# Dense experts' first products during the choice of experts, with a smaller second top-16 and bfloat16 one-hots

## The chip, the cores and the metric

One NeuronCore of a Trainium2 chip runs the whole program once. The metric is the time of one execution in microseconds, measured on the device; of several runs the median counts. Before the change three runs took 4050.58, 4060.43 and 4060.46 us, median 4060.43.

## The reference

A decoder step of two layers with width 1024, for a prompt of 512 tokens and 8 single tokens. Each layer mixes the tokens (attention and a recurrent branch, or a short convolution) and then runs `peer`, a mixture of 128 x 128 = 16384 experts of one neuron each. All of this kernel that matters here lies in `peer`:

```python
q = (xb @ w_q).reshape(blk, PEER_HEADS, 2, PEER_KDIM // 2)
s = jnp.einsum('thcd,hcnd->thcn', q, sub_keys)          # 8 heads, 2 halves, 128 keys
s1, i1 = lax.top_k(s[:, :, 0], 16); s2, i2 = lax.top_k(s[:, :, 1], 16)
cand = s1[..., :, None] + s2[..., None, :]              # 16 x 16 per head
sc, ci = lax.top_k(cand.reshape(blk, 8, 256), 16)
eidx = take(i1, ci // 16) * 128 + take(i2, ci % 16)
coef = softmax(sc) * gelu(einsum('td,thkd->thk', xb, u_tab[eidx]))
y = einsum('thk,thkd->td', coef, v_tab[eidx])
```

## The kernel before, in words

Tokens lie in tiles of 128: four prompt tiles and one of the 8 single tokens. `peer(l)` runs once per layer, in two stages.

**The choice.** TensorE makes the queries (lines 796, 808) and the scores (817); ScalarE copies them out of PSUM in the same order. VectorE chooses for the single tokens and then for the four tiles in turn (`tile(1)` to `tile(4)`): `choose` (1491) finds the top 16 of each key half in three rounds of MAX8, FIND_INDEX8 and MATCH_REPLACE8 on 128 columns, adds the 256 candidates per head (1524), repeats the search on them (1530), and reads the indices i1 and i2 at the places found, by one-hots of 2048 columns (1552 to 1556). Before these one-hots it signals `top_scores_ready`; ScalarE's `exps(k)` (1131) answers with the softmax's exponentials, and `gates` (1559) at the end of the tile waits for them. Then `chosen` lets TensorE turn the indices (`turn`, 821). During tiles 3 and 4 VectorE also makes 16 groups of one-hots each (`onehots`, 1575, two buffers), from which TensorE builds the gate matrix G of the first 32 chunks (`gates`, 828, line 835), which ScalarE copies to SBUF (1145).

Between the first and the second tile VectorE takes dot products of the single tokens' gathered rows (1633), and TensorE later adds up their values (874, "decode").

**The loop.** Prompt tiles 0 and 1 are done densely: the 16384 experts in 128 chunks of 128, in four ranges of 32. For a chunk SyncE loads 512 KB of u and of v (504, 507), TensorE makes the first product (`first`, 894), ScalarE its GELU (1182), VectorE multiplies by G (1686), TensorE makes the second product (`second`, 903), which adds up in four PSUM banks over all chunks. During a range, one-hots and gates for the range after it are made. Prompt tiles 2 and 3 are done by gathers: GpSimd fetches rows of u or v for 128 tokens at a time (551), four gathers of 512 KB per chunk into a ring of two groups of four, and VectorE takes dots (1698, ranges 0 and 2) or sums (1706, ranges 1 and 3).

Every engine works its own instructions strictly in program order, and semaphores tie them. So what an engine waits for holds up all that stands behind it. ScalarE's order around the change is `queries`, `scores(2)`, `exps(2)`, `turn(0)`, 16 x `gates`, `scores(3)`, `exps(3)`, `turn(1)`, 16 x `gates`, `exps(4)`; TensorE's is queries, decode, `scores`, `turn(0)`, 16 x `gates`, `scores`, `turn(1)`, 16 x `gates`, and then the loop.

Of the kernel before, what the change touches and what calls it, by code (L numbers as in the profile page):

```python
# [26 lines left out]
P = 128  # L27
D = 1024
# [47 lines left out]
DG = 2 * DK // GRP  # L76

# [14 lines left out]
def shape_constants():  # L92
# [27 lines left out]
    return {"c_oh": oh, "c_ohd": ohd, "c_ident": ident, "c_sel": sel, "c_rep": rep, "c_small": small}  # L120
# [78 lines left out]
def program(nc, ins, outs, ctx):  # L199
# [20 lines left out]
    AREA = 36860  # L220
# [75 lines left out]
    cand = at(25600, PH, 256)  # L296
# [4 lines left out]
    hif = at(28160, SEL)  # L301
    lof = at(28288, SEL)
    e1f = at(28416, SEL)
    e2f = at(28544, 2, SEL)
    e2s = at(28808, SEL)
    gsum = at(28800, PH)
    scd = area[0:DP, 24576:24576 + 2 * NKEY].rearrange("p (c n) -> p c n", c=2)
    pqd = at(35820, 2, PH, DP)
# [8 lines left out]
    e2o0 = [halves(8192 + i * OT * P // 2, OT // 2, P, 2) for i in range(2)]  # L317
    e1o0 = [halves(8192 + 1024 + i * 384, 3, OT // 2, CH, 2) for i in range(2)]
    hit0 = [halves(off, OT // 2, CH, 2) for off in (8192 + 1792, 10240)]
    pairs0 = area[:, 8192 + 1920:8192 + 2048].bitcast(BF16).rearrange("p (a b) -> p a b", b=2)  # L320

    eB = area[:, 29000:29000 + 640].bitcast(BF16).rearrange("p (a b) -> p a b", a=5)
    cfT = at(29000 + 640, P)
    eix = area[:, 29768:29768 + GT * SEL].bitcast(I32).rearrange("p (a b) -> p a b", a=GT)
    gt = at(30024, GT, SEL)
    dots = at(30280, SEL)
    coef = at(30408, SEL)
    d16 = at(30536, GBODY)
    ixs = area[:, 30552:30568].bitcast(I32)
    dex = at(30568, 2 * DK)  # L330
    dix = area[:, 30584:30592].bitcast(I32)
    ddot = at(30592, PH)
    dcf = at(30600, PH)
    dw = at(30608, PH, DEC)
# [10 lines left out]
    ring = [at(30700 + i * D, D) for i in range(6)] + [hn[:, i, :] for i in range(2)]  # L345
    xrep = gain[:, :]

# [72 lines left out]
    first_done = sem("first_done")  # L420
    gelu_done = sem("gelu_done")
# [18 lines left out]
    A_PEER = 2 * (TILES + 1) + PH + 1 + HC // 4 * (2 * TILES - 1) + DT + 2  # L440
# [9 lines left out]
    def _(sp):  # L450
        for c, v in (("c_ident", ident[:, :]), ("c_sel", selb[:, :, :]), ("c_rep", rep[:, :]),
                     ("c_small", small[:, :]), ("prm", prm[:, :])):
            sp.dma_start(v, ins[c]).then_inc(consts, 16)
# [39 lines left out]
        def tables(l):  # L493

            sp.wait_ge(mixer_steps, 5 + l)
            sp.wait_ge(outputs_stored, 16 * (7 + l))
            sp.wait_ge(scalar_dmas, 16 * (8 + 2 * l))
            for j in range(4):
                sp.dma_start(wqs[j], ins[f"wq{l}"][j]).then_inc(wq_landed, 16)
            sp.wait_ge(scores_ready, (l + 1) * (TILES + 1))  # L500
            with sp.Fori(0, NCH // CB) as j:
                for c in range(CB):
                    wait_apart(sp, go, first_done, j * CB + (l * NCH + c + 1))
                    sp.dma_start(us[c], ins[f"peer_ut{l}"][bass.ds(j * (CB * P) + c * P, P), :, :])\
                        .then_inc(u_landed[c], 16)
                    wait_apart(sp, go, second_done, j * CB + (l * NCH + c + 1))
                    sp.dma_start(vs[c % 2], ins[f"peer_v{l}"][bass.ds(j * (CB * P) + c * P, P), :])\
                        .then_inc(v_landed[c % 2], 16)
# [77 lines left out]
    def _(pe):  # L586
# [64 lines left out]
        pe.wait_ge(consts, 16 * 9)  # L651
# [133 lines left out]
        def peer(l, norm):  # L785
# [52 lines left out]

            last_queries()
# [26 lines left out]
            pe.sem_inc(queried, 1)  # L866

# [12 lines left out]
            scores(0, q1)  # L880
            turn(0)
            pe.wait_ge(dve_bank_free, nv[0])
            for n in range(CH // 2):
                gates(l * NCH + n, n, e2o0, e1o0)
            scores(1, q2)
            turn(1)
            for n in range(CH // 2, CH):
                gates(l * NCH + n, n, e2o0, e1o0)
            def first(n, c):

                wait_apart(pe, go, gelu_done, n + 1)
                wait_apart(pe, go, u_landed[c], (n - c) * 4 + 16)
# [18 lines left out]
            first(l * NCH, 0)  # L911
# [10 lines left out]
            for r in range(RANGES):  # L922
# [22 lines left out]
    def _(act):  # L945
# [158 lines left out]
        def peer(l, norm):  # L1104
# [42 lines left out]

            last_queries()
# [34 lines left out]

            for r in range(RANGES):
                with act.Fori(0, CH // CB) as j:
                    for c in range(CB):
                        n = j * CB + (l * NCH + r * CH + c)
                        gelu(n, c)
                        if r < RANGES - 1:
                            gates(n + CH, c, G[(r + 1) % 2], j * (CB * OT) + c * OT)  # L1190
# [32 lines left out]
    def _(dve):  # L1223
# [47 lines left out]
        dve.wait_ge(consts, 16 * 9)  # L1271
# [219 lines left out]
        def choose(r, nh, sc, wait_places, beside=()):  # L1491
# [31 lines left out]
            for h in range(nh):  # L1523
                dve.tensor_tensor(cand[0:r, h, :].rearrange("p (a b) -> p a b", a=TOPK),
                                  v16[0:r, 2 * h, :].unsqueeze(2).broadcast_to([r, TOPK, TOPK]),
                                  v16[0:r, 2 * h + 1, :].unsqueeze(1).broadcast_to([r, TOPK, TOPK]), ALU.add)\
                    .then_inc(dve_steps, 1)
            step.n += nh + 1
            dve.wait_ge(dve_steps, step.n)
            top16(nh, lambda h: cand[0:r, h, :], lambda h: s16[0:r, h, :],  # L1530
# [315 lines left out]
```

## Time and profile before

| | |
|---|---|
| median of three runs | 4060.43 us |
| the profiled execution | 4035.06 us, its span 4033.2 us |
| mean granted TensorE clock | 0.912 of full speed |
| TensorE, VectorE, ScalarE, GpSimd busy | 80%, 69%, 10%, 38% of the span |
| DMA | 1020.92 MB, mean 253 GB/s |
| the choice, layer 0 and layer 1 | 807 to 1089 us, 2575 to 2855 us |
| the loop, layer 0 and layer 1 | 1089 to about 2250 us, 2855 to about 4015 us |

A line of a busy-time view gives a stretch of the span, its length, then for TensorE's products, its weight loads, VectorE, ScalarE and GpSimd the busy us and in brackets the instructions, then the TensorE clock that was granted (1.0 is 2.4 GHz, 0.5 is 1.2 GHz), the busy share of the 16 DMA engines and GB/s. A line of the groups gives the source line, engine, operation, what is written from what, shapes and count; then busy us in all, the mean ns of one, and the idle time before. In a timeline, square brackets hold the idle time before an instruction and what ended it. PE is TensorE, DVE VectorE, ACT ScalarE, POOL GpSimd, SP SyncE; a q behind the name is that engine's sequencer.

### The profile page before, as it was taken

To read this page: it belongs to the slowest core of one execution; us is meant where nothing else is said; L and a number is where in the kernel's file an instruction comes from. 1 tells how busy PE (TensorE), PEld (TensorE's weight loads), DVE (VectorE), ACT (ScalarE), POOL (GpSimd) and SP (SyncE) were. 2 spreads that over 40 slices of the span, in tenths; PEclk is the share of its full clock that TensorE was granted. 3 is DMA by queue.
4 is the path that set the end of the run, shared out by engine and by line. 5 is a ranking of instruction groups with operands and counts; after the bars stand their busy time and mean duration, and the time that the engine had idled before them with its cause. 6 is when DMAs were issued, how large, how long until landed. Compare 5 with 4: busy or idle time off the path is not lost.

```text
span 4033.2 us, 54466 instructions
## 1 busy us (share of the span) xinstructions
PE 3233.8 (80%) x17422; PEld 2050.1 (51%) x17422; DVE 2778.2 (69%) x5784; ACT 405.4 (10%) x955; POOL 1540.1 (38%) x1447
## 2 busy tenths in 40 slices
PE   7948895893398888898888899972688898988876
PEld 3622123592255555555555684852455565555543
DVE  3887645299876777777666321699777787777656
ACT  1111111111011000000000100111011000000000
POOL 1446640011054555555454100020255555555543
PEclk9969896996599999999999899985899999999998
DMA  4689873222099999999999427120499999999997
GB/s 146 224 268 324 293 260 63 85 84 68 4 364 338 336 355 359 348 352 348 337 344 347 164 84 121 43 84 27 158 351 344 346 361 344 350 364 348 355 333 298
DMA packets 299036, 1020.92 MB, mean 253 GB/s; under 512 B 57789, under 2 KB 58213, under 8 KB 295726
## 3 DMA queue, kind: packets, MB, share of 16 engines
q0 software_dynamic: 188928, 687.95, 47.0%
q1 hardware_dynamic: 84784, 323.80, 21.4%
q10 hardware_dynamic: 25214, 7.72, 2.0%
q8 instruction: 66, 1.08, 0.1%
q14 instruction: 44, 0.36, 0.0%
HBM read 1013.64 MB, written 5.72 MB: 253 GB/s over the span
## 4 chain that ended last, share of the span: by engine, by line
DVE 36%; DMA 24%; PE 19%; issue 10%; POOL 8%; DVEq 1%; ACT 1%; POOLq 0%; SPq 0%; ACTq 0%
DVE area L1698 7%; POOL area L551 6%; DMA area<-peer_v_in,area 6%; DMA hn<-peer_u_in,area 5%; DMA area<-peer_u_in,area 5%; DVE hn L1706 5%; DVE xs L1706 5%; DMA hn<-peer_v_in,area 5%; PE ps L633 4%; PE ps L645 4%; PE ps L718 3%; DMA area<-cache_k_in,area 3%; PE ps L796 3%; DVE hn L1698 2%; DVE area L1591 2%
## 5 line engine op out<-in xcount | busy, mean ns | idle before, releaser
L903 PE MATMUL ps<-area 128*128 128x512 f32 x2048 | 988.4, 628 | 66.5 <-DVE area L1686 66.2
L894 PE MATMUL ps<-hT,area 128*128 128x256 f32 x4096 | 950.2, 386 | 104.2 <-DMA area<-peer_ut_in 103.8
L894 PEld LDWEIGHTS ps<-hT,area 128*128 128x128 f32 x4096 | 782.6, 193 | 353.0 <-issue 254.3
L551 POOL DMA_INDIRECT area<-peer_u_in,area x396 | 443.4, 1120 | 1165.3 <-DVEq L1708 741.7
L551 POOL DMA_INDIRECT area<-peer_v_in,area x396 | 423.4, 1069 | 627.8 <-DVEq L1708 430.1
L903 PEld LDWEIGHTS ps<-area 128*128 128x128 f32 x2048 | 388.8, 199 | 480.9 <-issue 479.5
L1698 DVE CUSTOM_DVE_ANT_0 area<-area,hn 128x1024 f32<-128x1024 f32 x384 | 450.6, 1223 | 209.2 <-DMA hn<-peer_u_in,area 109.7
L835 PE MATMUL ps<-area 128*128 128x32 bf16 x6144 | 196.4, 180 | 315.8 <-DVE area L1591 314.9
L1706 DVE SCALAR_TENSOR_TENSOR xs<-area,xs 128x1024 f32<-128x1024 f32 x192 | 246.7, 1285 | 223.3 <-DMA area<-peer_v_in,area 141.7
L835 PEld LDWEIGHTS ps<-area 128*128 128x128 bf16 x6144 | 182.8, 99 | 373.9 <-issue 362.2
L633 PE MATMUL ps<-area,hT 128*128 128x512 f32 (+1 forms) x560 | 249.9, 607 | 43.2 <-DVEq L1488 36.9
L1145 ACT COPY area<-ps 128x256 f32 (+1 forms) x256 | 95.4, 373 | 1753.7 <-PE ps L835 1746.1
L1706 DVE SCALAR_TENSOR_TENSOR hn<-area,hn 128x1024 f32<-128x1024 f32 x192 | 246.7, 1285 | 6.9
L535 POOL DMA_INDIRECT area<-cache_k_in,area x128 | 155.4, 1214 | 210.8 <-DVE area L1318 178.2
L1686 DVE TENSOR_TENSOR area<-area 128x256 f32<-128x256 f32 x256 | 108.9, 425 | 183.2 <-DVE hn L1706 49.3
L1326 DVE TENSOR_TENSOR area<-area,hn 128x1024 f32<-128x1024 f32 x128 | 156.6, 1224 | 105.5 <-DMA area<-cache_k_in,area 61.1
L645 PE MATMUL ps<-hT,area 128*128 128x260 f32 x1024 | 226.4, 383 | 2.6 <-PE ps L645 1.8
L645 PEld LDWEIGHTS ps<-hT,area 128*128 128x128 f32 x1024 | 193.9, 190 | 35.2 <-issue 5.3
L718 PE MATMUL ps<-area 128*8 128x512 f32 x412 | 199.6, 627 | 0.2 <-DMA area<-cache_v_in,area 0.2
L633 PEld LDWEIGHTS ps<-area,hT 128*128 128x128 f32 (+1 forms) x560 | 96.7, 175 | 195.0 <-issue 151.8
L551 POOL DMA_INDIRECT hn<-peer_u_in,area x132 | 172.9, 1310 | 40.3 <-issue 40.3
L1591 DVE TENSOR_TENSOR area<-area 128x256 bf16<-128x256 bf16 x768 | 179.0, 289 | 0.0
(252 smaller groups left out, 3174.3 us busy)
## 6 DMA issues: line engine op xcount, KB each, us to landing
area<-peer_ut_in SPq DMA_DIRECT2D x256, 512.0 KB
area<-peer_v_in SPq DMA_DIRECT2D x256, 512.0 KB
area<-wq_in SPq DMA_DIRECT2D x8, 2048.0 KB, 19.2
area<-w_in_c_in SPq DMA_DIRECT2D x6, 2048.0 KB, 8.0
area<-w_in_a_in SPq DMA_DIRECT2D x5, 2048.0 KB, 11.0
area<-peer_u_in,area POOLq DMA_INDIRECT x396
area<-peer_v_in,area POOLq DMA_INDIRECT x396
area<-w_out_a_in SPq DMA_DIRECT2D x2, 2048.0 KB, 10.4
```

Source lines behind the costliest of these rows:

```text
L535: pool.indirect_dma_start(slots[n % len(slots)].rearrange("p a c -> p (a c)"), None, ins[cache], bass.IndirectOffsetOnAxis(ap=pgi[:, n:n + ...
L551: pool.indirect_dma_start(ring[r], None, ins[what + str(l)], bass.IndirectOffsetOnAxis(ap=idx[:, i:i + 1], axis=0)).then_inc(rows_landed[h ...
L633: m = pe.matmul(b[0:rows(t), :], lhs[:, k, cols(t)], w[:, k, :], start=(k == 0), stop=(k == KD - 1))
L645: m = pe.matmul(b[:, 0:HALF], w[:, k, c * P:(c + 1) * P], hT[:, k, half * HALF:(half + 1) * HALF], start=(k == 0), stop=(k == KD - 1))
L718: m = pe.matmul(o[0:8, :], s[:, b_, j * SUB + i, :], vpages[g % len(vpages)][:, i, :], start=False, stop=(j == NG - 1 and i == SUB - 1), s ...
L835: m = pe.matmul(ps[6 + c % 2][:, i * CH:(i + 1) * CH], e2[c % 2][:, i // 2, :, i % 2], e1[c % 2][:, part, i // 2, :, i % 2], start=(part = ...
L894: m = pe.matmul(ps[c % 2][:, 0:DT * P], us[c][:, k, :], hT[:, k, 0:DT * P], start=(k == 0), stop=(k == KD - 1))
L903: m = pe.matmul(ps[2 + 2 * t + h][:, :], cT[:, c % 2, t * P:(t + 1) * P], vs[c % 2][:, h * 512:(h + 1) * 512], start=False, stop=False, sk ...
L1326: dve.tensor_tensor(kp, kp, qb[:, n // NG:n // NG + 1, :].broadcast_to([P, SUB, AW]), ALU.mult)\
L1591: m = dve.tensor_tensor(e1[c % 2][:, part], hit[c % 2], tokens(2 + part, CH), ALU.mult)
L1698: m = dve.tensor_tensor_reduce(row, row, hn[:, t, :], 1.0, 0.0, ALU.mult, ALU.add, d16[:, q:q + 1])
L1706: step(dve.scalar_tensor_tensor(acc[i % 2], row, d16[:, q:q + 1], acc[i % 2], ALU.mult, ALU.add))
```

## The change

**The second top-16** looks at 112 candidates per head and not 256: a pair of ranks (a, b) can only be among the best 16 if (a+1)(b+1) is at most 16, and 1 x 16, 3 x 8 and 12 x 4 pairs cover these. **The one-hots** become bfloat16: a place is compared with the first places of the 16 rows (for i1, by running differences) and with the 16 columns (for i2), multiplied by the indices, and added up in a halving tree in place of a reduction.

**The first product of 28 of the 128 chunks** moves from the loop into the choice, with its GELU: 8 behind the queries, 4 behind the third tile's scores, 12 between the first 16 gates, 4 behind the fourth tile's scores, on TensorE and on ScalarE. Their u chunks come through two buffers of 512 KB (the part of `hn` for the single tokens, and `gain`), and the results lie in the second half of G. In the loop one VectorE product of 128 x 7168 multiplies all 28 by G, and the first 28 chunks have gates, second product, one-hots and dots left. In the later chunks SyncE asks for u two chunks earlier, ahead of v. A constant of 256 KB more is loaded at the start.

The core of the diff (SyncE, TensorE, ScalarE, VectorE in this order):

```diff
+AHEAD = 28
+UCHUNKS = (NCH - AHEAD) // CB
...
+CAND = ((0, 1, 16), (1, 3, 8), (4, 12, 4))
+NCAND = sum(na * nb for _, na, nb in CAND)
...
+    acts = G[1][:, 0:AHEAD, :]
+    uahead = [hn[:, TILES, :].rearrange("p (k c) -> p k c", k=KD), gain[:, :].rearrange("p (k c) -> p k c", k=KD)]
...
+            for n in range(AHEAD):
+                if n == 0:
+                    sp.wait_ge(dec_rows_spread, l + 1)
+                elif n == 1:
+                    sp.wait_ge(dots_ready, l * (GT + 1) + 1)
+                else:
+                    sp.wait_ge(gelu_done, l * NCH + n + 1)
+                sp.dma_start(uahead[n % 2], table_u[n * P:(n + 1) * P, :, :]).then_inc(ahead_landed[n % 2], 16)
...
             sp.wait_ge(scores_ready, (l + 1) * (TILES + 1))
-            with sp.Fori(0, NCH // CB) as j:
+            for n in range(2):
+                v_chunk(n * P, n, l * NCH + n + 1)
+            sp.wait_ge(gates_in_psum, l * NCH + CH + 2)
+            for n in range(AHEAD, AHEAD + 2):
+                u_chunk(n * P, n % CB, l * NCH + n + 1)
+            for n in range(2, AHEAD):
+                v_chunk(n * P, n % CB, l * NCH + n + 1)
+            with sp.Fori(0, UCHUNKS - 1) as j:
...
+                    n = AHEAD + c
+                    u_chunk(j * (CB * P) + (n + 2) * P, (c + 2) % CB, j * CB + (l * NCH + n + 3))
+                    v_chunk(j * (CB * P) + n * P, c, j * CB + (l * NCH + n + 1))
...
+            def ahead(count):
+                for n in range(begun[0], begun[0] + count):
+                    pe.wait_ge(ahead_landed[n % 2], 16 * (l * AHEAD // 2 + n // 2 + 1))
+                    b = abank()
+                    for k in range(KD):
+                        m = pe.matmul(b[:, 0:DT * P], uahead[n % 2][:, k, :], hT[:, k, 0:DT * P],
+                                      start=(k == 0), stop=(k == KD - 1))
+                    m.then_inc(act_bank_full, 1)
+                begun[0] += count
...
             q2 = queries(2)
             pe.wait_ge(act_bank_full, na[0])
             pe.sem_inc(queried, 1)
+            ahead(8)
             pe.wait_ge(dec_coefs_ready, l + 1)
...
             scores(0, q1)
+            ahead(4)
             turn(0)
...
             for n in range(CH // 2):
                 gates(l * NCH + n, n, e2o0, e1o0)
+                if n % 4:
+                    ahead(1)
             scores(1, q2)
+            ahead(4)
             turn(1)
...
-            first(l * NCH, 0)
+            pe.sem_inc(first_done, AHEAD)
+            pe.wait_ge(coefs_ready, l * NCH + AHEAD + 2)
...
+            def second_ahead(n):
...
+                        m = pe.matmul(ps[2 + 2 * t + h][:, :], G[0][:, n, t * P:(t + 1) * P],
+                                      vs[n % 2][:, h * 512:(h + 1) * 512], start=False, stop=False, skip_group_check=True)
+                m.then_inc(second_done, 1)
...
+            for n in range(AHEAD):
+                if n == AHEAD - 1:
+                    first(l * NCH + AHEAD, 0)
+                gates(l * NCH + n + CH, n % CB, e2oh, e1oh)
+                second_ahead(n)
...
+            def ahead(count):
+                for n in range(begun[0], begun[0] + count):
+                    b = take()
+                    step(act.activation(acts[:, n, :], b[:, 0:DT * P], ACT.Gelu_apprx_tanh))
+                    act.sem_inc(act_bank_free, 1)
+                    act.sem_inc(gelu_done, 1)
+                begun[0] += count
...
             queries(1)
+            ahead(8)
             scores(2)
+            ahead(4)
             exps(2, P, PH)
             turn(0)
             for n in range(CH // 2):
                 gates(l * NCH + n, n, G[0], n * OT)
+                if n % 4:
+                    ahead(1)
             scores(3)
+            ahead(4)
             exps(3, P, PH)
             turn(1)
             for n in range(CH // 2, CH):
...
+            for a0, na, nb in CAND:
+                dve.tensor_tensor(cand[0:r, 0:nh, place:place + na * nb].rearrange("p h (a b) -> p h a b", a=na),
+                                  vv[:, :, 0, a0:a0 + na].unsqueeze(3).broadcast_to([r, nh, na, nb]),
+                                  vv[:, :, 1, 0:nb].unsqueeze(2).broadcast_to([r, nh, na, nb]), ALU.add)\
                     .then_inc(dve_steps, 1)
-            step.n += nh + 1
+                place += na * nb
+            step.n += len(CAND) + 1
...
+            dve.tensor_tensor(hot[0][0:r, 0:nh], by_head(pfb).unsqueeze(2).broadcast_to(shape),
+                              places[0:r, 0, :, :].unsqueeze(1).broadcast_to(shape), ALU.is_ge).then_inc(dve_steps, 1)
...
+            dve.tensor_tensor(hot[0][0:r, 0:nh], hot[0][0:r, 0:nh], i1b[0:r, 0:nh, :].unsqueeze(3).broadcast_to(shape),
+                              ALU.mult).then_inc(dve_steps, 1)
...
+            step(dve.tensor_tensor(hot[1][0:r, 0:nh], by_head(lob).unsqueeze(2).broadcast_to(shape),
+                                   places[0:r, 1, :, :].unsqueeze(1).broadcast_to(shape), ALU.is_equal))
+            step(dve.tensor_tensor(hot[1][0:r, 0:nh], hot[1][0:r, 0:nh],
+                                   i2b[0:r, 0:nh, :].unsqueeze(3).broadcast_to(shape), ALU.mult))
+            for j in (1, 2, 4):
+                for half in range(2):
+                    v = hot[half][0:r, 0:nh]
+                    dve.tensor_tensor(v[:, :, 0:TOPK:2 * j, :], v[:, :, 0:TOPK:2 * j, :], v[:, :, j:TOPK:2 * j, :], ALU.add)\
...
+            for half, dst in enumerate((e1f, e2s)):
+                v = hot[half][0:r, 0:nh]
+                dve.tensor_tensor(by_head(dst), v[:, :, 0, :], v[:, :, 8, :], ALU.add).then_inc(dve_steps, 1)
...
+                if r == 0:
+                    dve.wait_ge(gelu_done, l * NCH + AHEAD + 2)
+                def chunks(j, made=False):
...
+                        if not made:
+                            wait_apart(dve, go, gelu_done, n + 3)
...
+                if r == 0:
+                    step(dve.tensor_tensor(G[0][:, 0:AHEAD, :], G[0][:, 0:AHEAD, :], acts, ALU.mult))
+                    dve.sem_inc(coefs_ready, AHEAD)
+                    with dve.Fori(0, AHEAD // CB) as j:
+                        chunks(j, made=True)
+                    chunks(CH // CB - 1)
+                else:
+                    with dve.Fori(0, CH // CB) as j:
+                        chunks(j)
```

## Rows read from the trace of the kernel before

**Rows 1.** Busy time by stretch: engines' us (instructions), TensorE clock, DMA share, GB/s.

```profile
1009.00:1089.00 80.00, 13.88 (x388) 12.27 (x389) 77.78 (x307) 6.91 (x19) 0.00 (x0) 0.50 0.00 1
...
1100.00:1388.00 288.00, 254.06 (x1544) 166.84 (x1542) 212.26 (x461) 32.29 (x73) 153.71 (x142) 0.98 0.91 338
...
1965.00:2245.00 280.00, 231.68 (x728) 142.72 (x728) 173.56 (x163) 12.80 (x31) 135.07 (x137) 0.94 0.93 346
...
2775.00:2855.00 80.00, 13.77 (x387) 12.12 (x387) 78.03 (x308) 6.91 (x19) 0.00 (x0) 0.50 0.00 1
```

**Rows 2.** The same view of line 1686 alone: its runs (x), one a chunk.

```profile
1100.00:1388.00 288.00, 13.98 (x33) 0.98 0.91 338
...
2866.00:3159.00 293.00, 13.61 (x32) 0.98 0.90 331
```

**Rows 3.** VectorE's groups of instructions by shape (busy us, mean ns | idle before).

```profile
L1503 DVE FIND_INDEX8 area<-area 128x8 uint32<-128x256 f32 x64 | 25.5, 420 | 0.0
...
L1503 DVE FIND_INDEX8 area<-area 128x8 uint32<-128x128 f32 x128 | 33.9, 289 | 0.0
...
L1524 DVE TENSOR_TENSOR area<-area 128x256 f32<-128x256 f32 x64 | 22.1, 421 | 0.0
...
L1552 DVE TENSOR_TENSOR area<-area,small 128x2048 f32<-128x2048 f32 x16 | 36.7, 2297 | 0.6
...
L1586 DVE TENSOR_TENSOR area<-area 128x1024 bf16<-128x1024 bf16 x256 | 175.5, 685 | 0.0
...
L1591 DVE TENSOR_TENSOR area<-area 128x256 bf16<-128x256 bf16 x768 | 179.0, 289 | 0.0
```

**Rows 4.** Timeline of TensorE in the choice, layer 0 (start, us, what [idle before]).

```profile
902.32 10.46 PE L874 MATMUL ps<-area 128*8 128x512 f32 x24 [0.41 <-PE ps L796]
...
916.52 3.81 PE L817 MATMUL ps<-area 128*128 128x128 f32 x32 [0.30 <-PE ps L874]
...
929.72 0.90 PE L825 MATMUL ps<-ident,area 128*128 128x128 f32 x3 [9.39 <-DVEq L1643]
...
936.29 0.80 PE L835 MATMUL ps<-area 128*128 128x32 bf16 x24 [5.66 <-DVE area L1591]
...
939.10 0.80 PE L835 MATMUL ps<-area 128*128 128x32 bf16 x24 [2.01 <-DVE area L1591]
```

**Rows 5.** Timeline of VectorE, layer 0.

```profile
875.59 0.17 DVE L1638 TENSOR_TENSOR area<-area 128x8 f32<-128x8 f32 x1 [3.00 <-ACT area L1165]
...
928.44 0.29 DVE L1557 SCALAR_TENSOR_TENSOR area<-area 128x128 f32<-128x128 f32 x1
...
1100.55 0.42 DVE L1686 TENSOR_TENSOR area<-area 128x256 f32<-128x256 f32 x1 [11.91 <-ACT area L1182]
```

**Rows 6.** Timeline of TensorE in the loop, layer 0.

```profile
1110.87 3.68 PE L903 MATMUL ps<-area 128*128 128x512 f32 x8
...
1114.39 3.62 PE L894 MATMUL ps<-hT,area 128*128 128x256 f32 x16
```

**Rows 7.** DMA issues by line (transfers, KB each, median us to landing).

```profile
area<-cache_k_in,area POOLq DMA_INDIRECT x128, 5.5
```

**Rows 8.** Timeline of SyncE's queue: the first of five table transfers.

```profile
997.06 0.35 SPq L504 DMA_DIRECT2D area<-peer_ut_in  x1
```

**Rows 9.** Busy time in half a us (columns of rows 1): DMA's first bytes.

```profile
998.00:998.50 0.50, 0.00 (x0) 0.00 (x0) 0.50 (x1) 0.00 (x0) 0.00 (x0) 1.00 0.60 139
```

**Rows 10.** Timeline of ScalarE in the choice, layer 0.

```profile
921.05 1.28 ACT L1133 ACT_TABLE_LOAD   x1
...
922.35 0.31 ACT L1133 ACTIVATE area<-area 128x128 f32<-128x128 f32 x1
```

**Rows 11.** Chain of waits in the loop (start, us, what).

```profile
1135.81 4.68 DVE area L1698 x8
```

**Rows 12.** Who waited for whom (us in total, times, longest).

```profile
DVE area L1686 <- PE ps L903: 14.6, 24, 1.1
```

**Rows 13.** Busy time in the attention stage (columns of rows 1).

```profile
360.00:380.00 20.00, 14.50 (x37) 3.42 (x36) 17.00 (x29) 3.57 (x12) 15.62 (x13) 0.91 0.90 294
```

More of the change, by code:

```diff
@@ L76 @@
 DG = 2 * DK // GRP
+AHEAD = 28
+UCHUNKS = (NCH - AHEAD) // CB
+CAND = ((0, 1, 16), (1, 3, 8), (4, 12, 4))
+NCAND = sum(na * nb for _, na, nb in CAND)
+assert all((a + 1) * (nb + 1) > TOPK for a0, na, nb in CAND for a in range(a0, a0 + na))
+PLACES = [0] + [16 + 8 * a for a in range(3)] + [40 + 4 * a for a in range(12)]
 PRM = dict(conv_w=0, conv_b=16, ba=20, bi=24, lam=28, subln=32, sconv=33)
@@ L295, in program @@
     i16f = at(25344, HC, TOPK)
-    cand = at(25600, PH, 256)
+    cand = at(25600, PH, NCAND)
+    hot = [area[:, 25600 + i * 1024:25600 + (i + 1) * 1024].bitcast(BF16).rearrange("p (h j k) -> p h j k", h=PH, j=TOPK)
+           for i in range(2)]
     s16 = at(27648, PH, TOPK)
@@ L315, in halves @@
         return v.rearrange("p (a b c d) -> p a b c d", a=shape[0], b=shape[1], c=shape[2])
[L317 to L334, printed above, removed]
+    e2o0 = [halves(18432 + i * OT * P // 2, OT // 2, P, 2) for i in range(2)]
+    e1o0 = [halves(18432 + 1024 + i * 384, 3, OT // 2, CH, 2) for i in range(2)]
+    hit0 = [halves(off, OT // 2, CH, 2) for off in (18432 + 1792, 15360)]
+    pairs0 = area[:, 18432 + 1920:18432 + 2048].bitcast(BF16).rearrange("p (a b) -> p a b", b=2)
+    eB = area[:, 28808:28808 + 640].bitcast(BF16).rearrange("p (a b) -> p a b", a=5)
+    cfT = at(28808 + 640, P)
+    eix = area[:, 29576:29576 + GT * SEL].bitcast(I32).rearrange("p (a b) -> p a b", a=GT)
+    gt = at(29832, GT, SEL)
+    dots = at(30088, SEL)
+    coef = at(30216, SEL)
+    d16 = at(30344, GBODY)
+    ixs = area[:, 30360:30376].bitcast(I32)
+    dex = at(30376, 2 * DK)
+    dix = area[:, 30392:30400].bitcast(I32)
+    ddot = at(30400, PH)
+    dcf = at(30408, PH)
+    dw = at(30416, PH, DEC)
     G = [at(i * CH * DT * P, CH, DT * P) for i in range(2)]
@@ L420, in program @@
     first_done = sem("first_done")
+    ahead_landed = [sem(f"ahead_landed{i}") for i in range(2)]
     gelu_done = sem("gelu_done")
@@ L920, in chunks @@
                     second(n, c)
-            for r in range(RANGES):
+            chunks(CH // CB - 1, 0)
+            for r in range(1, RANGES):
                 with pe.Fori(0, CH // CB - (r == RANGES - 1)) as j:
@@ L1182, in gelu, with chunks @@
                 act.activation(ga[:, c % 2, :], ps[c % 2][:, 0:DT * P], ACT.Gelu_apprx_tanh).then_inc(gelu_done, 1)
-            for r in range(RANGES):
[L1185 to L1190, printed above, removed]
+            act.wait_ge(coefs_ready, l * NCH + AHEAD + 2)
+            with act.Fori(0, AHEAD // CB) as j:
+                for c in range(CB):
+                    gates(j * CB + (l * NCH + CH + c), c, G[1], j * (CB * OT) + c * OT)
+            def chunks(j, r):
+                for c in range(CB):
+                    n = j * CB + (l * NCH + r * CH + c)
+                    gelu(n, c)
+                    if r < RANGES - 1:
+                        gates(n + CH, c, G[(r + 1) % 2], j * (CB * OT) + c * OT)
+            for r in range(RANGES):
+                if r == 0:
+                    chunks(CH // CB - 1, 0)
+                else:
+                    with act.Fori(0, CH // CB) as j:
+                        chunks(j, r)
                 if r % 2 == 0:
```

122 lines of the change are left out of this document (76 added, 46 removed).

## The prediction

> **What bounds the kernel now.** I read the page's slices first: two long stretches have DMA at 9 tenths, and before each lies one with almost no DMA. The busy times by stretch [rows 1] name them. In the choice of experts (layer 0: 807 to 1089 us) VectorE is busy almost without a gap; in its last tile it works 77.8 us of 80, TensorE 13.9, and DMA nothing. Layer 1 gives the same figures there, so I take the layers alike. In the loop over the dense chunks (1100 to 2245) no engine is full, but DMA is at 0.91 and 0.93, at 338 and 346 GB/s. Each chunk asks for four gathers of 512 KB and two tables of 512 KB, 3.146 MB; the first range's 32 chunks take 288 and 293 us in the two layers [rows 2] (33 starts fall into the first stretch, so 32 whole chunks), 9.07 us each, or 347 GB/s. The last range has no one-hots to make, VectorE is 174 us of 280 there against 212 of 288, and it still takes 8.75 us a chunk: the bytes set the pace, not VectorE. So the change takes work from a loop that is bound by bytes and gives it to a stage that is bound by VectorE, and the question is in what order that stage's engines then wait for each other.
>
> **Smaller top-16.** Five instructions per head look at 112 columns and not 256. From 128 to 256 columns FIND_INDEX8 goes from 289 to 420 ns [rows 3], 1.02 ns a column; 144 columns less are 0.147 us, times 5 x 8 = 40 instructions 5.9 us a tile. The candidates become three adds of 704 columns together in place of eight of 256 at 421 ns [rows 3], pipelined about 1.0 against 2.8 us, and three small casts are new, 0.5: 1.3 us less.
>
> **bfloat16 one-hots.** Before: six passes over 2048 columns at 2.3 us [rows 3], 13.9 us. After: two compares, two products, a halving tree. The bf16 rows are 0.685 us for 1024 columns and 0.289 for 256 [rows 3], 0.52 ns a column, so a compare costs 1.2 us. The products read one operand with an innermost step of 0, for which no row exists: between 1.2 (the bf16 rows) and 2.3 us (the fp32 row). I take 2.3, as the pairs that the kernel before makes for its bf16 one-hots look like the way round this. The tree is 2 x (0.69 + 0.42 + 0.29 + 0.22) by the same slope, pipelined 3.0, and five fp32 steps on 128 columns 1.6: 2 x 1.2 + 2 x 2.3 + 4.6 = 11.6, 2.3 us less, or 4.5 with fast products. A tile of the choice is then 9.5 us shorter on VectorE, at most 11.7. The Trainium skill (Vector Engine (DVE) Microarchitecture Reference, 5.1) has such a product at one element a cycle; by it the first figure stands, by the bf16 rows the second, 2 us a tile apart; no run here shows such a product yet.
>
> **Where that gain goes.** Only tiles where VectorE ends last keep it. TensorE makes all queries without a gap up to 902.3 [rows 4], and VectorE waits 3.0 us, before the second tile, for a ScalarE result that stands behind them [rows 5]: that tile starts when TensorE lets it, so the first tile's gain is lost.
>
> **The 28 first products.** One is 16 instructions, 3.62 us on TensorE at the high clock [rows 6]. Two buffers hold their weights, and a buffer's round is 3.62 + ScalarE's GELU and its signals (0.6) + issue and landing. A gather of the same 512 KB lands 5.5 us after issue [rows 7]; in the one place where DMA was free, five such transfers issued from 997.06 on had bytes moving 1.0 us later [rows 8, 9], so with 1.5 us for 512 KB at 347 GB/s the floor is about 2.5. I take 4.0. A round is then 8.2, and a chunk costs 4.1 us; 3.62 at the floor, 4.9 at 5.5. The Trainium skill (DMA: Bandwidth & Descriptors, Anatomy of one DMA) gives about 2 us of fixed cost, by which the landing would be 3.5 and a chunk 3.9.
>
> What is queued behind them: on TensorE eight stand ahead of the decode products and of the third tile's scores, four more ahead of turn(0); on ScalarE all twelve stand ahead of exps(2), for which VectorE waits at the end of the second tile. Before, TensorE was done with the queries at 902.3, ran decode (14.2 us) and scores (3.8) [rows 4], exps(2) ran at 922.4 [rows 10], and VectorE needed it only after 928.4 [rows 5]. After: 902.3 + eight (two loaded, three rounds: 7.2 + 24.6 = 31.8) + 14.2 + 3.8 + four (15.4) = 967.5; GELU 0.5, the table load 1.28 and the exponential 0.31 [rows 10], VectorE's last steps 1.2: 970.8. Before, turn(0) began at 929.7 [rows 4]. **+41 us**, during which VectorE, ready at about 919, stands still. With nothing but TensorE's time it is +37, with landings of 5.5 us +48. POOL's eight gathers for the loop wait for the decode products and so go out some 32 us later; the loop needs them only at its start, but their 4 MB (12 us at 347 GB/s) meet the last of the twelve transfers, which is one more reason not to take the floor.
>
> Third tile: twelve products between sixteen gates. Four gates and three products take TensorE 4 x 0.8 + 3 x 3.62 = 14.1 us, up to 16 with the rounds; VectorE makes a one-hot group in 2.8 to 3.2 us (gates at 936.3 and 939.1 [rows 4]), and the groups have two buffers, so it is slowed by 0.4 to 1 us over eleven groups: +6 (4 to 10). Then exps(3) stands behind the sixteenth gate, a product, the scores and four products: 3.6 + 3.8 + 15.4 + 2.1 = 25, where VectorE after its last group needs about 15 for the rest: +10 (8 to 15). Against these its own -9.5: +6.5 (+2 to +14). Fourth tile: nothing beside it, -9.5 (-11.7). The choice: 41 + 6.5 - 9.5 = **+38 us a layer** (+28 to +53).
>
> **The loop.** It begins with VectorE waiting 11.9 us for the first product and its GELU [rows 5]; now one product of 7168 columns stands there, 7.7 us by the slope between the rows of 256 and 2048 columns [rows 3]: -4.2. Then 28 chunks need 2.62 MB. At 347 GB/s that is 7.55 us. VectorE per chunk: four dots 4.7 [rows 11], one-hots 1.7 (a compare of 1024, four passes of 256 columns, pipelined [rows 3]), waits and loop about 0.7: 7.1, the floor. The two bounds lie so close that I take 7.6, just over the bytes: 28 x (9.07 - 7.6) = -41; at 7.1 -55, at 8.3 -22. Sum **-45 us a layer**. TensorE needs 0.8 [rows 4] + 3.7 us [rows 6] of it; covered while its clock is high. On SP's queue the u tables now go out two chunks earlier than they did, which takes waits from TensorE; VectorE's waits for TensorE's second products in the loop are only 14.6 us in both layers [rows 12], so no gain is counted and 7 us a layer at most. The new constant of 256 KB costs the start 1 us (0.75 at 347 GB/s).
>
> **Sum.** 2 x (38 - 45) + 1 = -13 us against the profiled execution's 4035 us. That one is 25 us under the median of the runs, 4060; the difference is applied to the median: **4047 us**. A measurement of this kernel can tell about 0.3%, 12 us, from no change.
>
> **Rivals.** (a) *The moved products cost more waiting than they give back* (slower). A chunk moved returns 1.5 us of the loop; in front of exps(2) it costs 4.1, and is paid back only while VectorE's gain and the start cover it. With landings of 5.5 us the choice grows by 53; if the loop then comes to 7.9 us a chunk, through gathers that land no sooner, it returns 33 + 4: +16 a layer, 4060 + 33 = 4093. It decides from the point where the choice grows by more than 45. For it: the gap of VectorE from 919 on is in the order of the queues and can't be hidden by anything behind it. Against: DMA is nearly free there [rows 1], so 5.5, measured beside other traffic, is high. (b) *The loop falls to VectorE's floor.* 7.1 us a chunk and TensorE's own pace in the choice: 28 - 55 - 4 = -31 a layer, 3998. For it: DMA is at 0.91 and not at 1.0 in this range [rows 1]. Against: the last range, with much VectorE slack, does no better than 8.75. (c) *TensorE's clock.* In the choice it stands at 0.5 in the last tile, the 1.2 GHz level, while TensorE works 13.9 us of 80 [rows 1]; in 28 chunks it would work 4.4 of 7.6 us. At 1.2 GHz a chunk takes it 8.9 us, the loop keeps its 9 us, and only the cost is left: +34 a layer, 4128. Against: a stretch with 14.5 us of work in 20 had 0.91 of full speed [rows 13], and a slow TensorE is a busier one. (d) *The bf16 passes run no faster than fp32:* a tile gains 5 us less; +10 in all, 4057.
>
> **Chances.** Forecast 0.50 (own range 4015 to 4085), (a) 0.25, (b) 0.15, (c) 0.07, (d) 0.03. Faster by over 0.3%: half of the forecast and (b), with a little for a loop smoothed by early u tables, 0.42. Within: 0.17 of the forecast, (d), a part of (a), 0.24. Slower: the rest of the forecast and of (a), and (c), 0.34. The range goes from 3980, below (b), to 4115, above (a), and leaves (c) out.
>
> **What would show it.** Right: a gap of VectorE of some 50 us at the end of the second tile, ended by exps(2); a gap of about 10 before the third is handed on; a fourth tile of about 70 us; 28 chunks at 7.6 us with DMA still near 350 GB/s; one product of 7168 columns of 7.7 us. Wrong: no such gap (then the order of queues was misread, and it is faster than 3998), or chunks at 9 us with TensorE at 0.5.

## The result, and the profile after

The changed kernel takes 4091 us (median of 5), the kernel before 4051 (median of 5): ratio 1.0117, interval 1.007 to 1.0163. It is 40 us slower; forecast were 13 us less. The profiled execution of after has a span of 4099.9 us, 66.7 above that of before; it is the longest of its five, so the pair of traces shows a larger loss than the medians do.

The milestones come from TensorE's timeline: the first match of the decode heads (L853 before, L916 after), the first turn of the second and of the third tile, and the product with ones that opens the loop (L978 after). In us, layer 0 / layer 1:

| stretch | before | after | difference | predicted |
|---|---|---|---|---|
| choice up to the hand-on of the second tile | 123.3 / 121.8 | 164.5 / 161.8 | +41.2 / +40.0 | +41 |
| third tile | 79.5 / 79.5 | 84.2 / 84.0 | +4.7 / +4.5 | +6.5 |
| fourth tile | 79.7 / 79.7 | 68.6 / 68.2 | -11.1 / -11.4 | -9.5 |
| choice | 282.4 / 280.9 | 317.3 / 314.0 | +34.9 / +33.1 | +38 |
| loop, to the start of the last row's sum | 1162.8 / 1158.9 | 1156.1 / 1158.8 | -6.7 / -0.1 | -45 |

The rest is 2.1 us at the start and 3 to 4 us that the attention stage took more in this execution. The new constant and its cast need not be the cause of the 2.1: TensorE's first product stands at 26.1 us before and at 28.3 after, but also at 28.4 in experiment e2, which has no such constant. So the choice lost what was forecast, and the loop gave back nearly nothing.

The busy times of after by stretch, to hold against [rows 1] (engines' us and instructions in the order TensorE, its weight loads, VectorE, ScalarE, GpSimd, then the granted clock, DMA's share, GB/s): third and fourth tile, the 28 chunks, the second and the last range.

```profile
1009.00:1061.00 52.00, 48.78 (x429) 42.70 (x427) 36.12 (x161) 11.88 (x27) 0.00 (x0) 1.00 0.39 123
1061.70:1130.00 68.30, 13.47 (x387) 11.88 (x387) 66.34 (x314) 6.90 (x19) 0.00 (x0) 0.50 0.00 1
1140.00:1394.00 254.00, 158.24 (x953) 76.10 (x953) 175.86 (x374) 12.09 (x30) 134.80 (x124) 0.82 0.82 289
1430.00:1700.00 270.00, 244.97 (x1513) 160.84 (x1514) 217.58 (x317) 22.11 (x62) 140.83 (x140) 0.98 0.96 359
2002.00:2280.00 278.00, 232.31 (x728) 143.49 (x728) 173.26 (x162) 12.79 (x31) 133.09 (x137) 0.92 0.92 340
```

The third row is the finding. The 28 chunks take 9.03 us each (VectorE's first dot of the first one stands at 1140.2, that of the 29th at 1393.0) where the same 28 took 8.94 before; in layer 1 it is 9.09 for 9.26. But now **nothing in them is full**: TensorE works 158 of 254 us, VectorE 176, and DMA moves 289 GB/s where it moved 338 before [rows 1]. Taking 0.52 MB a chunk away lowered the rate and left the pace.

In the choice TensorE's timeline of after answers [rows 4]: the eight products, decode, the third tile's scores, the last of the four products, turn(0).

```profile
908.66 3.69 PE L897 MATMUL ps<-hT,hn 128*128 128x256 f32 x16 [0.30 <-PE ps L846]
...
936.69 3.72 PE L897 MATMUL ps<-hT,gain 128*128 128x256 f32 x16 [0.63 <-DMA gain<-peer_ut_in]
940.34 10.47 PE L938 MATMUL ps<-area 128*8 128x512 f32 x24
...
954.54 3.81 PE L867 MATMUL ps<-area 128*128 128x128 f32 x32 [0.30 <-PE ps L938]
...
970.57 3.62 PE L897 MATMUL ps<-hT,gain 128*128 128x256 f32 x16
977.45 0.90 PE L875 MATMUL ps<-ident,area 128*128 128x128 f32 x3 [3.27 <-DVEq L1790]
```

And VectorE's, for [rows 5]: the gaps ahead of exps(2) and exps(3), and the product of 7168 columns at the loop's start.

```profile
976.49 0.29 DVE L1708 TENSOR_REDUCE area<-area 128x8 f32<-128x128 f32 x1 [52.49 <-ACT area L1218]
...
1060.71 0.29 DVE L1708 TENSOR_REDUCE area<-area 128x8 f32<-128x128 f32 x1 [14.04 <-ACT area L1218]
...
1130.29 7.63 DVE L1863 TENSOR_TENSOR area<-area 128x7168 f32<-128x7168 f32 x1 [0.21 <-DVE area L1814]
```

VectorE stands still for 52.5 us, ended by the exponential that twelve products stand in front of. Rows of the groups and of the DMA issues settle what no row of before had (top-16 on the small list, compare, product with an innermost step of 0; landing of the early u transfers):

```profile
L1619 DVE FIND_INDEX8 area<-area 128x8 uint32<-128x88 f32 x32 | 7.1, 244 | 0.0
...
L1675 DVE TENSOR_TENSOR area<-area,places 128x2048 bf16<-128x2048 bf16 x4 | 4.9, 1226 | 0.1
...
L1690 DVE TENSOR_TENSOR area<-area 128x2048 bf16<-128x2048 bf16 x4 | 9.2, 2292 | 0.1
```

```profile
hn<-peer_ut_in SPq DMA_DIRECT2D x28, 512.0 KB, 3.5
```

### Who waits for whom in the 28 chunks

The waits of 1130 to 1400 (total us, times, longest). GpSimd's includes 185.8 us ahead of the loop, so it waited 82.5 us in 20 places inside.

```profile
POOL area L601 <- DVEq L1858: 268.3, 21, 185.8
...
DVE area L1848 <- DMA area<-peer_u_in,area: 45.7, 12, 5.9
...
DVE area L1848 <- DMA hn<-peer_u_in,area: 15.4, 9, 3.9
```

VectorE waits 61 us for rows to land, and GpSimd, which issues their gathers, waits longer than that for rows that VectorE has to free (L1858 is the end of a half's dots). Two parties that wait for each other can be a round: a half of the ring (one of its two groups of four rows) is asked for, lands, is used and is freed, and only then asked for again. Its length is to be seen in the two timelines. GpSimd, then VectorE, over one round of the second half:

```profile
1244.43 0.93 POOL L601 DMA_INDIRECT area<-peer_u_in,area  x1 [5.38 <-DVEq L1858]
1245.67 0.94 POOL L601 DMA_INDIRECT area<-peer_u_in,area  x1 [0.30 <-issue]
1246.91 1.61 POOL L601 DMA_INDIRECT hn<-peer_u_in,area  x1 [0.31 <-issue]
1248.82 1.98 POOL L601 DMA_INDIRECT hn<-peer_u_in,area  x1 [0.30 <-issue]
...
1260.60 1.26 POOL L601 DMA_INDIRECT area<-peer_u_in,area  x1 [3.50 <-DVEq L1858]
```

```profile
1255.06 1.23 DVE L1848 CUSTOM_DVE_ANT_0 area<-area,hn 128x1024 f32<-128x1024 f32 x1 [1.96 <-DMA hn<-peer_u_in,area]
...
1258.50 1.22 DVE L1848 CUSTOM_DVE_ANT_0 hn<-hn 128x1024 f32<-128x1024 f32 x1
```

Four issues 6.4 us (1244.43 to 1250.80), 4.3 until VectorE may start, four dots 4.7, 0.9 until GpSimd issues again: 16.2 us for two chunks. In all that time the half holds only these four rows; the other half's round, 1234.05 to 1252.02, took 18.0. The mean of the two is 17.1 us for two chunks, 8.5 us each; over all 28 chunks it is 18.1. The slices of 1230 to 1262 (0.8 us each) show what this does to DMA: around 1245, when one half's rows have all landed and the other's are only being asked for, the DMA engines run dry.

```profile
GB/s 353 297 410 415 389 348 333 369 389 399 312 282 230 287 353 384 379 364 123 5 169 317 318 323 297 364 190 215 369 149 189 353 389 323 261 353 369 328 394 410
```

The sign was there before the change. In the last range of the kernel before (waits of 1980 to 2240, within a stretch of [rows 1]) the two also wait for each other. That alone doesn't tell a round from a limit of bytes: rows that land late because no more bytes can be moved would make both wait as well. The experiments have to tell them apart.

```profile
POOL area L551 <- DVEq L1708: 105.4, 28, 8.5
...
DVE xs L1706 <- DMA area<-peer_v_in,area: 50.0, 14, 7.1
...
DVE xs L1706 <- DMA hn<-peer_v_in,area: 26.9, 12, 4.3
```

### The profile page after: what moved, and what is told of

It is laid out like the page before. It is cut to its first block, busy times and chain, and to the rows that moved or that the text cites. A ratio compares the mean times of both kernels' runs of the same rounds, so it can differ in the third digit from the quotient of the medians.

```text
span 4099.9 us, 53462 instructions
## 1 busy us (share of the span) xinstructions
PE 3283.5 (80%) x17422; PEld 2066.7 (50%) x17422; DVE 2684.1 (65%) x5825; ACT 393.7 (10%) x945; POOL 1512.1 (37%) x1447
## 4 chain that ended last, share of the span: by engine, by line
DVE 29%; PE 26%; DMA 26%; issue 9%; POOL 9%; ACT 1%; DVEq 1%; POOLq 0%; SPq 0%; ACTq 0%
POOL area L601 7%; DMA area<-peer_v_in,area 6%; DMA hn<-peer_u_in,area 6%; DVE area L1848 6%; DVE xs L1856 4%; DVE hn L1856 4%; DMA area<-peer_u_in,area 4%; PE ps L683 4%; PE ps L846 4%; PE ps L695 4%; DMA hn<-peer_v_in,area 4%; PE ps L897 4%; PE ps L768 3%; DMA area<-cache_k_in,area 3%; DVE hn L1848 2%
## 5 line engine op out<-in xcount | busy, mean ns | idle before, releaser
L601 POOL DMA_INDIRECT area<-peer_u_in,area x396 | 453.7, 1146 | 1264.4 <-DVEq L1858 762.2
L971 PE MATMUL ps<-area 128*128 128x512 f32 x1600 | 808.7, 652 | 99.8 <-DVE area L1836 99.3
L962 PE MATMUL ps<-hT,area 128*128 128x256 f32 x3200 | 723.3, 379 | 0.0
L962 PEld LDWEIGHTS ps<-hT,area 128*128 128x128 f32 x3200 | 608.0, 190 | 168.9 <-issue 96.6
L971 PEld LDWEIGHTS ps<-area 128*128 128x128 f32 x1600 | 317.6, 208 | 450.3 <-issue 449.0
L987 PE MATMUL ps<-area 128*128 128x512 f32 x448 | 264.6, 745 | 0.0
L695 PEld LDWEIGHTS ps<-hT,area 128*128 128x128 f32 x1024 | 193.9, 190 | 35.1 <-issue 5.3
L846 PE MATMUL ps<-hT,area 128*128 128x128 f32 x1536 | 177.0, 279 | 0.0
```

The costliest lines, as they stand in the source:

```text
L601: pool.indirect_dma_start(ring[r], None, ins[what + str(l)], bass.IndirectOffsetOnAxis(ap=idx[:, i:i + 1], axis=0)).then_inc(rows_landed[h ...
L695: m = pe.matmul(b[:, 0:HALF], w[:, k, c * P:(c + 1) * P], hT[:, k, half * HALF:(half + 1) * HALF], start=(k == 0), stop=(k == KD - 1))
L846: m = pe.matmul(b[:, c * P:c * P + P], wqs[g][:, k, c * P:(c + 1) * P], hT[:, k, cols(t)], start=(k == 0), stop=(k == KD - 1))
L962: m = pe.matmul(ps[c % 2][:, 0:DT * P], us[c][:, k, :], hT[:, k, 0:DT * P], start=(k == 0), stop=(k == KD - 1))
L971: m = pe.matmul(ps[2 + 2 * t + h][:, :], cT[:, c % 2, t * P:(t + 1) * P], vs[c % 2][:, h * 512:(h + 1) * 512], start=False, stop=False, sk ...
L987: m = pe.matmul(ps[2 + 2 * t + h][:, :], G[0][:, n, t * P:(t + 1) * P], vs[n % 2][:, h * 512:(h + 1) * 512], start=False, stop=False, skip ...
```

## The experiments

Theory R: the round of the gather ring sets the loop's pace, before and after. Rivals: B, bytes (the prediction's reading); C, TensorE's clock and the second products in the 28 chunks; and, for the choice, that not the order of the queues but TensorE's time for the products costs the 41 us. The kernel before took 4038 us beside these runs, and the ratios are against that; the row of after stands with its own ratio to 4051. Pace is the mean distance in us between the first row operations (dots or sums) of successive chunks on VectorE, over the first 28 chunks and, in each of the other three ranges, over its 31 distances (layer 0):

| kernel | us | ratio, interval | first 28 | ranges 2, 3, 4 |
|---|---|---|---|---|
| before | 4038 | | 8.94 | 8.78 8.98 9.05 |
| after | 4091 | 1.0117, 1.007 to 1.0163 | 9.03 | 8.79 9.00 9.03 |
| e1 small lists only | 3982 | 0.9858, 0.9823 to 0.9894 | 9.01 | 8.67 9.00 9.24 |
| e2 before, pairs | 3836 | 0.95, 0.9467 to 0.9533 | 8.28 | 8.35 8.07 7.95 |
| e3 after, pairs | 3801 | 0.9406, 0.9372 to 0.944 | 7.30 | 8.16 7.75 7.58 |
| e4 after, no v in the 28 | 4063 (one run) | | 8.20 | 8.73 8.75 9.15 |
| e5 after, products late | 3986 | 0.9887, 0.9853 to 0.9922 | 9.00 | 8.62 8.78 9.01 |
| e6 e5 with pairs | 3700 | 0.9171, 0.9137 to 0.9204 | 7.31 | 8.15 7.75 7.56 |
| e7 e1 with pairs | 3784 | 0.9388, 0.9356 to 0.9421 | 8.45 | 8.35 8.16 7.77 |
| e8 before, freeing in pairs | 3899 | 0.967, 0.9639 to 0.9702 | 8.42 | 8.38 8.39 7.91 |

**e1: the change without its moved products.** The hunks of the candidates, of the one-hots and of the constant, without these:

```diff
-AHEAD = 28
-            ahead(8)
-            ahead(4)
...
```

> The kernel before with the smaller second top-16 and the bfloat16 one-hots alone, no product moved, the loop as before. By the working of the choice: the first tile's gain is lost (the second starts when TensorE and ScalarE let it), the second tile gains about 5 us (VectorE is done at about 919, exps(2) runs at 922.4 as before), the third and fourth 9.5 to 11 each: 25 us a layer, minus 2 us once for the new constant, 4050 - 48 = about 4003 us; turn(0) at 924 or 925 and not at 929.7. The rival, that the queries and the queues of ScalarE and TensorE set every tile: no gain, 4050. The loop stays at 8.8 us a chunk in both.

3982 us. The kernel before took 4038 and not the 4050 that the expectation starts from, so this half of the change is worth 56 us by itself, where 48 were expected. The tiles took 117.1, 68.3 and 68.6 us, 28.4 less than before in layer 0. VectorE still waits for exps(2) (5.2 us) at the end of the second tile, where the changed kernel waits 52.5:

```profile
925.03 0.29 DVE L1615 TENSOR_REDUCE area<-area 128x8 f32<-128x128 f32 x1 [5.19 <-ACT area L1152]
```

So the 28 products cost 317.3 - 254.0 = 63 us of layer 0's choice, and not only the 35 by which it grew.

**e2 and e3: the ring handed over in pairs**, in the kernel before and in the changed one. A new semaphore frees a half's first two rows after their two dots, and each pair of rows has its own landing semaphore:

```diff
-                    wait_apart(pool, go, row_groups_free, i * (GBODY // GRP) + (g0 + n + 1))
-                    group(l, what, ixs[:, n * GRP:(n + 1) * GRP], n % 2)
+                    for pair, free in enumerate((first_rows_free, row_groups_free)):
+                        wait_apart(pool, go, free, i * (GBODY // GRP) + (g0 + n + 1))
+                        group(l, what, ixs[:, n * GRP:(n + 1) * GRP], n % 2, range(2 * pair, 2 * pair + 2))
...
-                        wait_apart(dve, go, rows_landed[half], j * 128 + 64 * (base + c // 2 + 1))
...
+                            if i % 2 == 0:
+                                wait_apart(dve, go, rows_landed[2 * half + i // 2], j * 64 + 32 * (base + c // 2 + 1))
...
+                            if i == 1:
+                                dve.sem_inc(first_rows_free, 1)
```

> The kernel before, with the eight gather rows handed over in pairs (four groups of two, each with its own semaphores both ways) and not in two halves of four; nothing else. Theory R (the loop's pace is the round of a half: four dots 4.9 us, 0.8 us until GpSimd goes on, four gathers issued in 5 to 7.7 us, 5 to 6 us until they have landed, 16 to 19 us for two chunks): a round gets 4 to 6 us shorter, and the pace falls from 8.83 us a chunk to what the bytes allow, 3.146 MB at the 372 GB/s that the fastest stretch shows, 8.46: 128 x 0.37 x 2 = 95 us, 3955. Theory B (the bytes at about 347 GB/s set it, as the prediction had it): no change, 4050 within 15.

> The changed kernel with the same hand-over in pairs. Theory R: the 28 chunks without u transfer fall from 8.9 to about 7.5 us (2.62 MB at 350 GB/s 7.5, VectorE's own work 7.1), the other 100 from 8.85 to 8.46: (28 x 1.4 + 100 x 0.39) x 2 = 156 us under the changed kernel, about 3935, and under e2. Theory B (in the 28 chunks something other than the ring, contention or TensorE's clock): the 28 chunks stay at 8.9, 4090 or at most 40 us less.

Theory B falls: with the same bytes, the same work and the same number of rows e2 is 202 us faster. The gain is twice what R's expectation held, because that still took 372 GB/s for a ceiling; the third range runs at 8.07 us a chunk, 3.146 MB / 8.07 = 390 GB/s. Busy times of a stretch of that range:

```profile
1650.00:1870.00 220.00, 208.53 (x1295) 137.06 (x1293) 181.37 (x392) 19.34 (x54) 144.51 (x124) 1.00 1.00 390
```

In e3 (3801 us, where R expected about 3935) the 28 chunks come down to 7.30 us, and VectorE's waits for gathers in them from 61 to 1.3 us. Busy times of e3, the 28 chunks, the third and the last range:

```profile
1145.00:1345.00 200.00, 140.96 (x906) 67.29 (x907) 173.50 (x365) 10.58 (x29) 134.27 (x122) 0.88 0.94 350
...
1660.00:1880.00 220.00, 217.99 (x1382) 147.12 (x1378) 187.70 (x403) 20.75 (x58) 155.07 (x128) 1.00 1.02 405
...
1910.00:2120.00 210.00, 192.29 (x660) 123.51 (x659) 151.28 (x145) 10.39 (x27) 131.99 (x124) 1.00 1.03 408
```

In the first row VectorE works 174 of 200 us, at an even pace; in the second TensorE works 218 of 220, and neither it nor VectorE waits for a transfer. Those are bounds by an engine, as the rows of before and after showed none. In the third row VectorE and GpSimd wait for each other again (34 and 56 us of the 210), while 408 GB/s are moved: whether a round or the bytes set that range's pace isn't shown, and it is why waits both ways are a sign of a round and no proof. The Trainium skill (Perfetto Trace Analysis, Roofline) says that one core, when it alone draws on the memory that it shares with another, can have more than its share of 358 GB/s, up to what its DMA engines carry, about 435. The 405 GB/s here agree, and by it 338 GB/s was no ceiling.

**e4: the 28 chunks without v.** One row of the v table instead of 128, and no second products, so that part of the dense sum is left out:

```diff
-                sp.dma_start(vs[c % 2], table_v[bass.ds(first_row, P), :]).then_inc(v_landed[c % 2], 16)
+                sp.dma_start(vs[n % 2][0:1, :], table_v[n * P:n * P + 1, :]).then_inc(v_landed[n % 2], 16)
...
-                        m = pe.matmul(ps[2 + 2 * t + h][:, :], G[0][:, n, t * P:(t + 1) * P],
-                                      vs[n % 2][:, h * 512:(h + 1) * 512], start=False, stop=False, skip_group_check=True)
-                m.then_inc(second_done, 1)
+                pe.sem_inc(second_done, 1)
```

> The changed kernel, but in the 28 chunks the v table isn't loaded (one row of 4 KB in place of 512 KB) and the second products aren't made, so that part of the dense experts' sum is left out. A chunk is 2.1 MB, and TensorE has only the gates to do. Theory R: the chunks stay at 8.3 to 8.9 us, DMA falls to about 240 GB/s. Bytes: 2.1 MB at 347 GB/s 6.0, so VectorE's 7.1 us. TensorE's clock, or its second products, as the cause: 7.1 to 7.5 us as well.

8.20 us in layer 0, just below R's 8.3 to 8.9, and 8.66 in layer 1, where the rivals wanted 7.1 to 7.5; and this with a third less to move than before and TensorE at work 56 of 250 us:

```profile
1140.00:1390.00 250.00, 56.48 (x824) 43.74 (x824) 190.75 (x408) 13.70 (x35) 157.24 (x136) 0.57 0.80 272
```

That excludes B and C for this stretch: the granted clock is lower than in after (0.57 against 0.82), and the pace is better by 0.4 to 0.8 us. The DMA packets of the traces show where this comes from: from the end of a half's fourth issue to its last byte it takes 5.4 and 5.7 us in the changed kernel (layers 0 and 1, mean of the 26 halves of the 28 chunks that are issued in the loop) and 3.9 and 4.4 in e4. That is 1.3 to 1.5 us of a round, 0.7 a chunk. In the kernel before it is 5.6 and 5.9: why leaving out u's bytes shortened this by only 0.2 us, and leaving out v's by 1.3 to 1.5, stays open.

**e8: only the freeing in pairs.** e2 with one landing semaphore for each half, as before.

```diff
-    rows_landed = [sem(f"rows_landed{i}") for i in range(4)]
+    rows_landed = [sem(f"rows_landed{i}") for i in range(2)]
```

> The kernel before, where only the freeing of the rows is told in pairs (GpSimd may start a half's first two gathers two dots, 2.45 us, sooner), the landing still by halves of four. Theory R: a half's round falls by 2.45 us, 1.2 a chunk at most, down to the floor of 8.0 to 8.2 that e2 shows: 0.4 to 0.75 us a chunk, 256 chunks, 100 to 190 us, 3850 to 3940. If instead e2's gain came from VectorE starting on the first two rows that have landed: within 30 us of 4038.

3899, within R's 3850 to 3940: GpSimd's earlier start alone brings 139 of e2's 202 us; the rest comes with telling the landing in pairs, so that VectorE starts on the first one.

**e5: the same products, other places.** None ahead of exps(2) and exps(3); sixteen behind the gates of the fourth tile, in TensorE's and in ScalarE's list.

```diff
-            ahead(8)
...
             scores(0, q1)
-            ahead(4)
...
             for n in range(CH // 2, CH):
                 gates(l * NCH + n, n, e2o0, e1o0)
+                ahead(1)
```

> The changed kernel with the 28 first products in another order: none ahead of exps(2) and exps(3), twelve between the gates of the third tile as before, sixteen between those of the fourth, one behind each. If the order of the queues made the cost of the second tile (47 us more than e1 from the choice's start to turn(0), and 16 us more in the third tile), the second tile falls back to e1's 117 us, the third to 68 + 6 = 74, and the fourth grows from 69 to at most 79 (sixteen rounds of 4.1 us and sixteen gates of 0.8): the choice gets 63 - 16 = 47 us a layer shorter than the changed kernel's, 4091 - 94 = 3997. The loop stays at 8.9 us a chunk (the ring), so this is no faster than e1, 3982. Rival: TensorE's time for the products costs the choice wherever they stand, and no more than 20 us a layer come back, 4050 or more.

3986, where 3997 were expected. The tiles took 117.3, 70.4 and 81.6 us (117, 74 and at most 79 expected). The second tile is back at e1's time, so **the order of the queues made the whole 47 us there**; the third pays 2 us for its twelve products, so nearly all of its cost had been exps(3) behind four of them; the fourth pays 13 for sixteen. And with 28 products moved at 15 us and not 63, this is still no faster than e1 (3982): the 28 chunks return nothing, at 9.00 us for e1's 9.01.

**e6 and e7: both causes mended, and what the rest of the change is then worth.** e6 is e5 with the edit of e2, e7 is e1 with it.

> The order of e5 with the gather rows handed over in pairs. If both causes are as found, they add: e3's 3801 minus 2 x 47 = 3707 us; 28 chunks at 7.3 us, the others at 7.5 to 8.2. If the pairs had already taken what the order gives, 3780 or more.

> e1 (smaller lists, bfloat16 one-hots, no product moved) with the gather rows in pairs: the gains add, 3836 - 56 = 3780 us. Against e6 it gives the worth of the 28 moved products when neither the order nor the ring is in their way: +16 us in the choice, -53 in the loop (from e3 against e2: 36 us in two layers with a choice that is 35 longer), 37 us a layer, so 70 us behind e6.

3700 and 3784, for 3707 and 3780 expected. What the change has beyond e1, the moved products and SyncE's earlier requests for u, cost some 105 us in the change (after against e1) and is worth 84 in e6 against e7 (70 expected). With the pairs alone it still costs 17 (e3 against e7), so it takes both causes mended. The 84 are not the products' alone. The loops of the two layers are 115 us shorter in e6 than in e7: 7 of these at the start, 59 in the 28 chunks, and 49 in the other 100, from which no product was moved. There TensorE waits for u's transfers in e7 (layer 0, ranges 2 to 4: 19 us of 1350 to 1610, 14 of 1620 to 1860, 21 of 1880 to 2110) and not at all in the like stretches of e6, which points to the earlier requests; the two were not tried apart. Against the 32 us more that e6's choices take, the products by themselves bring about 34. e6 takes 8.3% less time than the kernel before.

## Why the prediction was wrong

**Right: the choice.** The hand-on of the second tile came at +41.2 and +40.0 us for 41, and the gap of VectorE, "some 50 us", at 52.5, ended by exps(2). That the cover is gone and what is queued behind what was read from the order of the lists and from [rows 4, 5, 10]. The landing came at 3.5 us, where the sum took 4.0 between 2.5 and 5.5. The Trainium skill (DMA: Bandwidth & Descriptors, Anatomy of one DMA) has a fixed cost of about 2 us, from which the prediction estimated 3.5. The trace agrees, though that section is on transfers that GpSimd issues and these are SyncE's. The product with an innermost step of 0 takes 2.29 us for 2048 columns in bfloat16, as much as in fp32 [rows 3]: the first of the two figures. The Trainium skill (Vector Engine (DVE) Microarchitecture Reference, 5.1), which has one element a cycle for it, is borne out. The third tile's term had its parts wrong (slower one-hot groups 6, of which e5 shows 2; VectorE's wait ahead of exps(3) 10, measured 14.0), its sum near.

**A slip of counting.** The small list has 88 candidates (16 + 24 + 48), not the 112 that the description of the change and the prediction say (the prediction's 704 columns, 8 x 88, have it right). The five instructions take 0.24 us on 88 columns for 0.42 on 256: 7 us a tile and not 5.9. This is most of why the fourth tile gained 11 and not 9.5.

**Right: the loop's start.** 13.7 us from the opening product to the first dot before, 9.9 after: -3.8 for -4.2, with a product of 7.63 us for 7.7.

**Wrong: "the bytes set the pace, not VectorE"**, and with it the term 28 x (9.07 - 7.6) = -41 us. Measured are 9.03 and 9.09 us a chunk in the two layers, for 8.94 and 9.26 before: a term of -1. The step that failed is one of the first paragraph: a chunk's bytes over its time, 347 GB/s, was taken for a limit because DMA stood at 0.91, and because the last range, with less to do for VectorE, was no faster. Both are just as true of a round: [rows 1] show DMA engines that nearly always have a packet under way, not engines that could move no more (390 GB/s in e2, 405 in e3); and that two ranges with different work run at one pace speaks against VectorE, but not for the bytes. What the runs show in place of the bytes is the round of the ring's halves between GpSimd and VectorE: with the same bytes, handing the rows over in pairs took 202 us off the kernel before (e2), and in the changed kernel it brought the 28 chunks from 9.03 to 7.30 us (e3). The waits of the pair, both ways (shown above for the kernel before), would have raised the doubt, and they weren't read. The estimate of VectorE's floor, 7.1 us, was sound (7.30 in e3); it was just not next in line.

**The rivals.** (c) had the right outcome for the loop, "keeps its 9 us", by a cause that e3 and e4 exclude. (a) came near in time (4093 against 4091), but by luck and not in place: it wanted landings of 5.5 us and a choice that grows by 53, and had the loop at 7.9. Its clause "gathers that land no sooner" comes nearest to the cause. (b), VectorE's floor in the 28 chunks, is what e3 has, with the ring mended. (d) is excluded for the compares (1.23 us for 2048 columns) and holds for the products.

**The sum.** Put the measured terms in: 2 x (34 - 3.4) + 2 = +63 us for the profiled pair, whose spans differ by 66.7 with what the attention stage took. The medians differ by 40 to 53; if the choices' 68 us are fixed by the queues, the loops of the other executions gave back up to 30 us in all. That is argued, as one execution of each has a trace; why they vary stays open.

## What to carry to other kernels

When an engine waits for a transfer and the transfer's issuer waits for that engine, the bytes per second may be a result and not a limit: work out the round (issue, landing, use, hand-over) over what is in flight, and compare it with the pace, before counting a gain from fewer bytes or less work; a run with the same bytes and a shorter round decides. Free and announce ring slots in smaller pieces: two for four, with not a byte more of memory, was worth 5% here (one by one wasn't tried). And work moved into an idle engine belongs behind whatever the busy engine will ask of that one next; the same 28 products cost 63 us of a choice with sixteen of them ahead of the exponentials, and 15 with none there.

## What was unexpected of the hardware

- Gathers and table loads together moved 405 GB/s in e3 over 220 us, DMA's share at 1.02; 0.91 to 0.96 at 338 to 359 GB/s, in the kernels before and after, looked nearly as full.
- Issuing one gather of 512 KB keeps GpSimd for 0.93 us, but for 1.61 and 1.98 us beside VectorE's dots (rows of the round above). Of the 111 issues in the 28 chunks, all that took 1.4 to 2.0 us lay beside dots for most of their time, those with no dot beside them took 0.93 to 1.32; a few beside dots took under 1 us, too. It is part of the round: four issues took 5.0 us in one half and 6.4 in the other.
